# A decoder step's index scores and top-k choice: two query tiles projected earlier, and one count moved to other engines

### Which function is being tuned?

```python
def _index_select(qi, wi, ki, pos_q, k_sel):
    dots = jnp.einsum('bqhd,bkd->bqhk', qi, ki).astype(jnp.float32) * IDX_DIM ** -0.5
    score = jnp.einsum('bqh,bqhk->bqk', wi.astype(jnp.float32) * IDX_HEADS ** -0.5, jax.nn.relu(dots))
    admissible = jnp.arange(ki.shape[1])[None, :] <= pos_q[:, None]
    _, idx = lax.top_k(jnp.where(admissible, score, -jnp.inf), k_sel)
    return idx, idx <= pos_q[None, :, None]
...
    qc, kc, vc, gc, qi, ki, wi = _odd_project(_rmsnorm(h, norm), w_in)
```

### What was edited?

Two of the eight query tiles (6 and 7, six units) are projected inside the index block, between the dots. The index scores of the last 16 prompt rows are made with heads and rows together on 128 partitions. The ScalarE queue fetches no index pages any more; SyncE's queue has 9 of 16 pages and GpSimd's 7 (before 6, 5 and 5). In the choice block the loop over bits is unrolled; the seventh tile's comparison is done by GpSimd and its sum by ScalarE, in a fixed order among ScalarE's copies out of PSUM. The last 24 rows of gates, keys and values go to three column groups of TensorE, and the rows are no longer copied to a staging tile. A wait for output stores moves from the end of the block before into the index block. The parts of the diff with this work:

```diff
-                    load_pair(sp, io["w_in_o"][0], 2 * P * k, m.ring[:, k], m.pf1_in[k])
+                    load_pair(sp, io["w_in_o"][0], 2 * P * QUERY_PAIRS[k], m.ring[:, k], m.pf1_in[k])
...
-                sp.wait_ge(m.s_out, 16 * m.n_out)
...
+def query_units(nc, m, io):
+    NS = len(SLICES)
+    product, copied = m.sem("qu_product"), m.sem("qu_copied")
+    w = io["w_in_o"][0]
+    def place(u):
+        return u // (2 * NS), 2 * QUERY_PAIRS[u // (2 * NS)] + u % (2 * NS) // NS, SLICES[u % NS]
+    def load(sp, n):
+        sp.wait_ge(product, 2 * NS * (n - 1))
+        load_pair(sp, w, 2 * P * QUERY_PAIRS[n], m.ring[:, n % 2], m.pf1_in[n % 2])
+    def make(pe, u, bank, half=None):
+        n, f, (t0, tn) = place(u)
+        if u % (2 * NS) == 0 and half != 1:
+            pe.wait_ge(m.pf1_in[n % 2], 16 * (n // 2 + 1))
+        for c in range(KC) if half is None else range(KC // 2 * half, KC // 2 * half + KC // 2):
+            last = nc.tensor.matmul(m.ps[:, bank, 0:tn], m.ring[:, n % 2, c, f % 2 * P:f % 2 * P + P],
+                                    m.actT[:, c, t0:t0 + tn], start=(c == 0), stop=(c == KC - 1))
+        if half != 0:
+            last.then_inc(product, 1)
+    def copy(act, u, bank):
+        n, f, (t0, tn) = place(u)
+        act.wait_ge(product, u + 1)
+        nc.scalar.activation(m.qT[:, f, t0:t0 + tn], m.ps[:, bank, 0:tn], ACT.Copy, scale=float(P) ** -0.5)\
+            .then_inc(copied, 1)
+    return load, make, copy, copied
+QUERY_PAIRS = (3, 0, 1, 2)
+EARLY_UNITS = 6
...
-    SP_PAGES, ACT_PAGES = range(0, 6), range(6, 11)
-    POOL_PAGES = range(11, N_PAGES)
+    SP_PAGES, POOL_PAGES = range(0, 9), range(9, N_PAGES)
+    SLOTS, UNIT_BANK, TAIL_AT = 3, 6, 2
+    _, make_unit, copy_unit, unit_copied = units
     with ExitStack() as own:
         E = own.enter_context
...
+        halves = {3 * k + 2: k for k in range(2, 2 * EARLY_UNITS)}
+        TAIL_SUM = 3 * 2 * EARLY_UNITS
+        assert TAIL_SUM < len(chunks)
+        tail_parts = [(c, min(512, L - c)) for c in range(0, L, 512)]
+        tail_out = lambda k: m.ps[32 * (k // 2):32 * (k // 2) + TAIL, UNIT_BANK + k % 2, 0:tail_parts[k][1]]
...
+                sp.dma_start(own_row[:], io["c_own_row"]).then_inc(s["small_in"], 16)
                 sp.dma_start(own_mask[:], io["c_own_mask"]).then_inc(s["small_in"], 16)
                 sp.wait_ge(s["zeroed"], 1)
                 with nc.allow_non_contiguous_dma(reason="indexer weights onto partitions"):
                     for b in range(NB):
-                        sp.dma_start(wcol[RB * b:RB * b + HI, :], w[TAIL + b:TAIL + b + 1, FULL, :])\
+                        sp.dma_start(wcol[RB * b:RB * b + HI, 0:1], w[TAIL + b:TAIL + b + 1, FULL, :])\
                             .then_inc(s["small_in"], 16)
+                    for h in range(HI):
+                        at = 64 * (h % 2) + TAIL * (h // 2)
+                        sp.dma_start(wcol[at:at + TAIL, 1:2], w[0:TAIL, FULL, h:h + 1]).then_inc(s["small_in"], 16)
                 for p in range(PAIRS):
                     for q in range(2):
                         for j in SP_PAGES:
                             load_page(sp, p, q, j, s["pages_sp"])
+                sp.wait_ge(m.s_out, 16 * m.n_out)
...
-                            last = nc.tensor.matmul(dots(n, parity, c, c1), m.qiT[rows, a, t * P:t * P + R],
-                                                    m.kiT[rows, c:c1], start=True, stop=True)
+                make_unit(pe, 0, UNIT_BANK)
+                pe.wait_ge(s["qt_out"], 1)
+                for k, (c, n) in enumerate(tail_parts):
+                    last = nc.tensor.matmul(m.ps[:, TAIL_AT + k, 0:n], qt[:], m.kiT[:, c:c + n], start=True, stop=True)
+                last.then_inc(s["dots_t"], 1)
+                pe.wait_ge(s["swap_in"], 16)
+                nc.tensor.matmul(m.ps[:, UNIT_BANK + 1, 0:4 * NB].rearrange("p (a b) -> p a b", b=NB), swap[:],
+                                 m.qiT[:, :, L:T], start=True, stop=True).then_inc(s["swapped"], 1)
+                for j, (n, c, c1) in enumerate(chunks):
+                    t, a = pairs[n]
+                    if j == 1:
+                        pe.wait_ge(s["relued_t"], 1)
+                    if j >= SLOTS:
+                        pe.wait_ge(s["relued"], 2 * (j - SLOTS + 1))
+                    for parity in range(2):
+                        rows = slice(64 * parity, 64 * parity + 64)
+                        last = nc.tensor.matmul(m.ps[:, 2 * (j % SLOTS) + parity, 0:c1 - c],
+                                                m.qiT[rows, a, t * P:t * P + P], m.kiT[rows, c:c1], start=True, stop=True)
                     last.then_inc(s["dots"], 1)
+                    if j in halves:
+                        u, half = halves[j] // 2, halves[j] % 2
+                        if u == 1:
+                            pe.wait_ge(s["qs_out"], 1)
+                        else:
+                            pe.wait_ge(unit_copied, u - 1)
+                        make_unit(pe, u, UNIT_BANK + u % 2, half)
+                    if j == TAIL_SUM:
+                        pe.wait_ge(unit_copied, EARLY_UNITS)
+                        pe.wait_ge(s["wz_out"], 1)
+                        for k, (c, n) in enumerate(tail_parts):
+                            last = nc.tensor.matmul(tail_out(k), wzt[:], relu_t[:, c:c + n], start=True, stop=True)
+                        last.then_inc(s["summed_t"], 1)
...
-                mine = [(p, q, j) for p in range(PAIRS) for q in range(2) for j in ACT_PAGES]
-                assert len(mine) <= 2 * len(pairs)
-                for n, (t, a) in enumerate(pairs):
-                    R, W = shape(t)
...
+                for j, (n, c, c1) in enumerate(chunks):
+                    act.wait_ge(s["dots"], j + 1)
                     for parity in range(2):
                         head = 2 * n + parity
-                        if head >= 4:
+                        if c == 0 and head >= 4:
                             act.wait_ge(s["summed"], head - 3)
-                        at = bank(n, parity)
-                        src = m.ps[0:R, at:at + (W + 511) // 512, :].rearrange("p a b -> p (a b)")[:, 0:W]
-                        nc.scalar.activation(r[0:R, head % 4, 0:W], src, ACT.Relu, scale=64 ** -0.5)\
-                            .then_inc(s["relued"], 1)
-                    for k in range(2 * n, min(2 * n + 2, len(mine))):
-                        load_page(act, *mine[k], s["pages_act"])
+                        nc.scalar.activation(r[:, head % 4, c:c1], m.ps[:, 2 * (j % SLOTS) + parity, 0:c1 - c], ACT.Relu,
+                                             scale=64 ** -0.5).then_inc(s["relued"], 1)
+                    done = halves.get(j - 1, 0)
+                    if done % 2:
+                        copy_unit(act, done // 2, UNIT_BANK + done // 2 % 2)
                 for j in range(5):
                     act.wait_ge(s["dots_s"], j + 1)
                     n = 512 if j < 4 else NB
-                    nc.scalar.activation(relu[:, 512 * j:512 * j + n], m.ps[:, j if j < 4 else 7, 0:n], ACT.Relu,
...
+        UNIT_US, TOKEN_US, LOOP_US, LOOP_AT = 4.8, 7.1, 8.0, 30.0
+        at = lambda i: (i - EARLY_UNITS + 1) * UNIT_US if i < UNITS else \
+            (UNITS - EARLY_UNITS) * UNIT_US + (i - UNITS + 1) * TOKEN_US
+        order = sorted([(at(i), "out", i) for i in range(EARLY_UNITS, TOKENS)]
+                       + [(LOOP_AT + LOOP_US * i, "count", i) for i in range(BITS)])
...
+            @block.sync
+            def _(sp):
+                load_unit(sp, 2)
+                sp.dma_start(bits[:], m.bits).then_inc(s["bits_in"], 16)
+                sp.dma_start(next_bits[:], m.next_bits).then_inc(s["bits_in"], 16)
+                for j, g in enumerate(groups):
+                    sp.dma_start(wt[:, :, 512 * j:512 * j + 512], w[:, :, g[0]:g[0] + g[1]]).then_inc(w_in[j], 16)
+                load_unit(sp, 3)
+                sp.dma_start(kept_bias[:].rearrange("p h c -> p (h c)"), m.near).then_inc(m.near_in, 16)
+                for t in range(NT):
+                    sp.wait_ge(copied, UNITS + NG * t + 2)
...
+            @block.gpsimd
+            def _(pool):
+                for i in range(BITS):
+                    pool.wait_ge(s["cand_out"], i + 1)
+                    nc.gpsimd.tensor_scalar(hits_last[:], x_last[0:r_last],
+                                            cand[0:r_last, LAST_J:LAST_J + 1].bitcast(F32), None, ALU.is_ge)\
+                        .then_inc(s["hits_out"], 1)
...
+            @block.scalar
+            def _(act):
+                def out(i):
+                    if i < UNITS:
...
+                    t, j = (i - UNITS) // NG, (i - UNITS) % NG
+                    r, spot = tile_rows(t), 32 * j if i >= TOKENS else 0
+                    act.wait_ge(s["made"], i - UNITS + 1)
+                    if j < 2:
...
+                def total(i):
+                    act.wait_ge(s["hits_out"], i + 1)
```

(180 more changed lines are left out.)

112 lines of the change are left out of this document (34 added, 78 removed).

### What does the profiler show before the change?

One profiled execution on the slowest core, in us unless ns is written; L12 is line 12 of the kernel. 1 busy time (PEld: TensorE's weight loads), 2 busy tenths in 40 slices (PEclk: granted clock), 3 DMA queues, 4 the chain that ended last, 5 costly groups with the idle time before them and its releaser, 6 DMA issues. The chain is left out here.

```text
span 2419.9 us, 30474 instructions
## 1 busy us (share of the span) xinstructions
PE 2154.8 (89%) x9806; PEld 1285.9 (53%) x9806; DVE 1102.7 (46%) x2439; ACT 675.2 (28%) x1559; POOL 269.7 (11%) x357
## 2 busy tenths in 40 slices
PE   7999899999788887788789999966999996988997
PEld 3444466655677775466543444622654434665443
DVE  1000000182566554999513121047988886762122
ACT  3121000031333434667410021025011115653110
POOL 0000000000333320211211121020000000001311
PEclk9999999998898995999879999978999997998999
DMA  8010112010000002210164555111400002103855
GB/s 269 22 56 29 56 35 69 13 38 1 5 10 10 5 10 76 65 45 18 43 185 141 170 170 175 37 51 29 155 0 26 26 19 72 60 12 119 280 175 171
DMA packets 127349, 178.39 MB, mean 74 GB/s; under 512 B 23176, under 2 KB 96712, under 8 KB 125792
## 3 DMA queue, kind: packets, MB, share of 16 engines
q1 hardware_dynamic: 94536, 129.55, 16.3%
q0 software_dynamic: 10256, 25.10, 3.2%
q10 hardware_dynamic: 22416, 22.00, 3.1%
HBM read 147.07 MB, written 29.61 MB: 73 GB/s over the span
## 5 line engine op out<-in xcount | busy, mean ns | idle before, releaser
L583 PE MATMUL banks<-actT 128*128 128x350 f32 (+1 forms) x960 | 284.1, 459 | 8.0 <-ACTq L593 8.0
L583 PEld LDWEIGHTS banks<-actT 128*128 128x128 f32 x960 | 183.1, 191 | 108.1 <-ACTq L593 8.2
L209 PE MATMUL banks<-fr_w,actT 128*128 128x512 f32 (+1 forms) x640 | 238.9, 531 | 0.0
L510 PE MATMUL banks<-ptg_w,heads 128*128 128x512 f32 (+1 forms) x432 | 185.8, 592 | 1.7 <-ACT heads L457 1.7
L3538 DVE TENSOR_SCALAR_CACHE_REDUCE ch_hits<-c_chosen,ch_cand 128x384 bf16<-128x384 f32 (+1 forms) x186 | 175.9, 946 | 21.2 <-DVE ch_cand L3543 15.4
L209 PEld LDWEIGHTS banks<-fr_w,actT 128*128 128x128 f32 x640 | 114.2, 194 | 126.9 <-issue 126.9
L2508 PE MATMUL banks<-a_weights,actT 128*128 128x512 f32 x384 | 174.9, 604 | 0.0
L510 PEld LDWEIGHTS banks<-ptg_w,heads 128*128 128x128 f32 (+1 forms) x432 | 77.7, 180 | 109.3 <-issue 109.3
L1859 ACT ACTIVATE aa_prob<-aa_prob,aa_mx 128x128 f32<-128x128 f32 (+7 forms) x128 | 98.2, 768 | 86.3 <-DVE aa_mx L1957 71.8
L2508 PEld LDWEIGHTS banks<-a_weights,actT 128*128 128x128 f32 x384 | 70.9, 192 | 96.5 <-issue 96.5
L648 PE MATMUL banks<-actT,kv_rows 128*128 128x350 f32 (+1 forms) x384 | 121.1, 475 | 1.0 <-PEq L376 1.0
(11 more groups left out here) (523 smaller groups left out, 3443.1 us busy)
## 6 DMA issues: line engine op xcount, KB each, us to landing
tok_rows<-fr_stage SPq DMA_DIRECT2D x8, 1028.0 KB, 4.0
fr_w<-w_in_e_dram SPq DMA_DIRECT2D x8, 1024.0 KB, 19.9
a_pages<-cache_a_k_dram SPq DMA_DIRECT2D x58, 128.0 KB, 3.1
c_pages<-cache_c_k_dram SPq DMA_DIRECT2D x54, 128.0 KB, 3.8
c_pages<-cache_c_k_dram POOLq DMA_DIRECT2D x49, 128.0 KB, 4.2
actT<-w_in_e_dram SPq DMA_DIRECT2D x6, 1024.0 KB, 5.4
a_weights<-w_out_e_dram SPq DMA_DIRECT2D x3, 2048.0 KB, 12.8
a_pages<-cache_a_v_dram SPq DMA_DIRECT2D x48, 128.0 KB, 3.2
```

The source lines that it names most:

```text
L209: last = nc.tensor.matmul(m.ps[:, j, 0:g[1]], m.actT[:, c, t * P:t * P + P], weights[j][:, c, :], start=(c == 0), stop=(c == KC - 1))
L510: last = nc.tensor.matmul(m.ps[0:r, j, 0:g[1]], rows[:, slot, c, 0:r], weights[j][:, c, :], start=(c == 0), stop=(c == KC - 1))
L583: last = nc.tensor.matmul(m.ps[:, NS * j + k, 0:tn], wring[:, s, c, j * P:(j + 1) * P], m.actT[:, c, t0:t0 + tn], start=(c == 0), stop=(c ...
```

### How fast was the old version?

| | |
|---|---|
| time, median of 3 | 2413.74 us (2412.49 to 2415.76) |
| profiled execution | 2421.65 us, its span 2419.9 us |
| TensorE, VectorE, ScalarE, GpSimd busy over the span | 89%, 46%, 28%, 11% |
| index block, first to last instruction | 1593.0 to 1690.8 us |
| choice block, first instruction to the first of the attention | 1691.1 to 2008.6 us |
| last step of VectorE's search | 2007.25 us |
| TensorE before the attention's first matmul | idle 13.36 us |

### What was predicted before the run?

VectorE was taken to end the choice block, with GpSimd's comparison, ScalarE's sum and ScalarE's fixed order bounding the gain; 2414 - 39 (choice block) + 10 (SyncE's page loads) = 2385 us, range 2364 to 2408.

### What happened to the run time?

Change in run time: -0.25%.

The changed kernel takes 2407.53 us (median of 12; 2404.6 to 2419.06) beside 2415.68 us for the kernel before (median of 12): ratio 0.9975, 95% interval 0.9963 to 0.9987. That is 8 us faster by the medians and 6 by the ratio, whose interval allows 3 to 9.

| stretch, in the traces | before | after | difference |
|---|---|---|---|
| samples' dots begin | 1681.3 | 1696.9 | |
| index block ends, choice block begins | 1691.1 | 1708.0 | +16.9 us |
| first count of the choice block to the first comparison of the attention | 317.5 us (1691.9 to 2009.4) | 293.1 us (1708.8 to 2001.9) | -24.4 us |

The account below looks back on a forecast made before the run.

Parts of the forecast that it names:

- the last sum: Choice block: ScalarE's order, with sums 8.0 us apart from 30 us on, puts the last sum near 270 us.
- 2.35 us a turn would leave it: Choice block: VectorE ends it; 2.35 us of each turn leave VectorE, which alone would bring the turn to about 7.3 us.
- GpSimd's comparison of 2056 columns: Choice block: comparison may take 2 to 4 us, ScalarE's sum about 2.2; together they roughly hide behind the six counts.
- the other side: Choice block: GpSimd takes 5.6 us, sums wait behind copies, turn 10 us, block about 339, kernel near 2446; slower given 0.08.
- ScalarE's fixed order: Choice block: the order of ScalarE's work puts the sums 8.0 us apart from 30 us on.
- TensorE's 250 us fit: Choice block: TensorE needs 18 units of 4.71 us and 24 of 6.88 us, 250 us, and fits.
- A block of about 278 us, 39 less: Choice block: with the last copies and key turns it takes about 278 us instead of 317.5, minus 39.
- SyncE's 72 page loads: Index block: 72 loads and eight small ones take 81 to 90 us from about 1604; dots begin near 1691, plus 10.
- The units fit into TensorE's idle time: Index block: the six units (28 us) fit into TensorE's idle time; the block gains little from a shorter last tile.

### Why was the prediction wrong?

The kernel became faster as forecast, but by 8 us and not by 29. Of the 22 us between 2385 and 2407, 15 lie in the choice block and 7 in the index block. Of the 15, 11.5 stand at the last sum: it was forecast 270 us into the block and began at 281.5.

- **VectorE ended the choice block, and 2.35 us a turn would leave it.** Right. The old turn of 9.73 us lost that count, and VectorE's own work in a turn fell to 6.6 us, further than the 7.3 that the count alone would give; the difference is the unrolled loop, below.
- **GpSimd's comparison of 2056 columns takes 2 to 4 us and, with ScalarE's sum, hides behind the six counts.** This is the step that failed. I scaled a row of another operation (2.02 us for 1024 columns with two inputs) down, because the comparison has one. It took 5.49 us. With the sum (1.92 + 0.19) and VectorE's three small steps it forms a chain of 8.42 us, and VectorE waited 1.79 us of every turn. That chain is the main cause in the choice block: with half the columns given to GpSimd and ScalarE the comparison took 2.91 us and the sum 1.06 + 0.19, and the block lasted 264.4 us instead of 293.1. The prediction had the figure, 5.6 us, in its sentence on the other side, and priced the turn there at 10 us, as if ScalarE's copies delayed every sum; they didn't.
- **ScalarE's fixed order sets the sums 8.0 us apart.** Wrong for this kernel: with GpSimd at 5.49 us it held back the first sum alone, by 12.1 us. With half of GpSimd's columns ScalarE did wait for TensorE's products and the sums came 7.54 us apart, near the forecast. With the sums placed 12 us earlier in the order the block became 5.4 us shorter and the kernel took 2403.1 us.
- **TensorE's 250 us fit.** Right, 249.8. It waited 28.7 us at the end, about what the six units (the query projections moved into the index block) had cost it (6 x 4.71 = 28.3). In this form of the kernel the earlier projection therefore buys little: both blocks end by something else. That is read from the trace; no run moved the units back.
- **A block of about 278 us, 39 less.** It was 293.1, 24.4 less, and not for the reason given. With the count put back on VectorE and everything else kept, the block took 296.8 us and the kernel 2411.8: 20.7 of the 24.4 us are there without the moved count. They are the unrolled loop's, 0.67 us a turn that the prediction didn't price: the counts took as long as before, and VectorE's idle time ahead of six of them fell from 21.2 to 6.6 us. The moved count brought 0.64 us a turn and gave most of it back before the first turn, in it, and behind the last, so that the kernel's time beside the kernel before is the same with it and without it (ratios 0.9975 and 0.9977). That the sign came out as forecast was therefore luck: the moved count's 3.7 us alone, by the traces, wouldn't have paid for what the index block lost.
- **SyncE's 72 page loads make the index block about 10 us longer.** The mechanism was right and the size was off: it was 16.9 us. The loads began at 1606.6 us and not at 1604, kept the full 1.245 us each where I had allowed for less, and the samples' part (the dots that wait for the pages, and what follows them) then ran at a granted clock of 0.73 instead of 0.83 and took 1.3 us longer. With 56 loads on SyncE and 72 on GpSimd instead of the reverse, the dots began 18.8 us earlier and the kernel took 2389.5 us.
- **The units fit into TensorE's idle time in the index block, which gains little.** The first is right, the second too low: the prompt's scores, six units included, were finished at 1672.4 us, 10.5 earlier than the 1682.9 of the kernel before. TensorE had its part done at 1666.5 and idled 30.4 us for the pages. From 1602 to 1666.5 us it was busy 59.6 of 64.5 us at a granted clock of 1.00, before 54.1 of 78.0 (1602 to 1680) at 0.79, and its 512-column dots took 613 ns a record instead of 756. The late pages hid this gain.

So the measured 8 us are the difference of two blocks: the choice gained 24.4 us, mostly by unrolling a loop, and the index block lost 16.9, because 24 of the 40 page loads taken from ScalarE's queue were put on SyncE's, which already had 48.

### What carries over to other kernels?

Work moved off the engine that ends a loop's turn is worth only the gap to the chain that it then forms, so add up the slower engine, the sum behind it and the steps that wait for both, and price the slower engine by the same operation or by its dearest row. When loads leave one queue, multiply what each other queue then issues by its pace; here the last issues, 1657 us on GpSimd and 1695 us on SyncE, told the whole cost. An edit that also unrolls a loop needs a term for that, and an experiment that keeps it alone.

### What did the runs show of the hardware?

VectorE's sign flips and GpSimd's first comparison got in each other's way. The sign flips (VectorE multiplies the scores by a sign ahead of the search; groups by line and shape) in the changed kernel, where GpSimd starts its first comparison beside them:

```profile
L3706 DVE TENSOR_SCALAR c_chosen<-c_chosen,c_sign 128x512 f32<-128x512 f32 x1 | 5.6, 5553 | 0.0
...
L3706 DVE TENSOR_SCALAR c_chosen<-c_chosen,c_sign 128x1024 f32<-128x1024 f32 x1 | 0.8, 752 | 0.0
```

and with the count on VectorE, where GpSimd stands still:

```profile
L3701 DVE TENSOR_SCALAR c_chosen<-c_chosen,c_sign 128x512 f32<-128x512 f32 x1 | 0.5, 486 | 0.0
```

The 512-column flip took 5.55 us instead of 0.49: it ended 0.3 us behind GpSimd's 5.71 us. A flip needn't stall until GpSimd ends, though: with half of GpSimd's columns the first comparison lasted 3.14 us, and of the three flips begun beside it after the first, the 512-column one took 1.15 us, the 640-column one its usual 0.55, and the 768-column one 1.34 instead of 0.62. The counts, which run beside GpSimd in all 31 turns, weren't slowed at all (946 ns on average in both). The flips cost 0.52 ns a column ((752 - 421)/640 from the 384- and 1024-column forms), the counts about twice that. The Trainium skill, "GPSIMD Engine Reference", section Specifications, says that GpSimd's access to SBUF is shared with VectorE and collides with instructions of VectorE in a 2-port performance mode or with two inputs in SBUF, the on-chip memory. The stalled flip and the untouched counts agree with that; that the flips run in such a mode and the counts don't is guessed from their cost a column and not shown.

GpSimd's comparison cost (5.489 - 2.911)/1016 = 2.54 ns a column with one tensor input on 40 partitions, more than the 1.98 ns (2024/1024) of the two-input row that I had scaled from and less than the 2.76 (2823/1024) of the dearest 1024-column row in the trace of the kernel before, which would put 2056 columns at 5.7 us:

```profile
L1003 POOL TENSOR_TENSOR actT<-dp_N_NT,b_masks 128x1024 f32<-128x1024 f32 x16 | 44.9, 2823 | 88.1 <-ACT dp_N_NT L1057 88.1
```

The Trainium skill, "GPSIMD Engine Reference", section Engine selection, calls one-input work on GpSimd roughly line rate. The comparison here took 2.3 times VectorE's 2.35 us for the same 2056 columns and their sum, so the two differ, and the measurement decides.
